# Expert output biases moved into the middle of the expert loop, and the last expert turn written out with two embedding products in it

### What does this kernel compute?

```python
def moe(h, w_router, b_router, w_gate_up, b_gate_up, w_down, b_down):
    logits = h @ w_router + b_router
    topv, topi = lax.top_k(logits, 4)          # 4 of 32 experts for each row
    gates = jax.nn.softmax(topv, axis=-1)
    ...
    def expert_block(args):
        xb, e = args
        gu = xb @ w_gate_up[e] + b_gate_up[e]  # 1024 -> 2048
        g, u = gu[:, :1024], gu[:, 1024:]
        g = jnp.minimum(g, 7.0)
        u = jnp.clip(u, -7.0, 7.0)
        glu = g * jax.nn.sigmoid(1.702 * g)
        return ((u + 1.0) * glu) @ w_down[e] + b_down[e]
    # each row: the sum of its experts' outputs, times their gates

def first_block(x, p, ...):
    ...
    x = x + moe(rmsnorm(x, g_ffn), ...)
    gate = jax.nn.sigmoid(rmsnorm(x, g_ple) @ w_ple_gate)
    x = x + (p @ w_ple_proj) * gate            # p: 256 x 256
    return rmsnorm(x, g_final)
```

### What does the change do?

The loops of TensorE and ScalarE are split behind group 4 (turn 16), and the gates' transposes and the bias products stand in the gap, in the bank of selT. The last group of TensorE and VectorE is written out behind the loop. In its last turn nothing is gathered for a turn that doesn't follow; in the place of the two gathers stand the first two of the four embedding products, which read ring buffer 0. Behind the last scatter only the other two are left.

```diff
-        with pe.Fori(0, groups_n) as group:
+        def turns_pe(group, final=False):
             for turn in range(GROUP):
                 it = group * GROUP + turn
+                ending = final and turn == GROUP - 1
...
-                pe.wait_ge(*k.at("sel_ready", it + 2))
-                b, full = turn_claim(pe, ("gather", 0), it)
-                gather_turn(b, 0).then_inc(full, 1)
-                transposed(1, it)
-                b, full = turn_claim(pe, ("gather", 1), it)
-                gather_turn(b, 1).then_inc(full, 1)
+                if not ending:
+                    pe.wait_ge(*k.at("sel_ready", it + 2))
+                    b, full = turn_claim(pe, ("gather", 0), it)
+                    gather_turn(b, 0).then_inc(full, 1)
+                    transposed(1, it)
+                    b, full = turn_claim(pe, ("gather", 1), it)
+                    gather_turn(b, 1).then_inc(full, 1)
+                else:
+                    turn_evacuated(pe, ("rows", 0), it)
+                    with k.inside("ple"):
+                        ple_proj_pe(k, pe, 0, 0)
+                    transposed(1, it)
+                    with k.inside("ple"):
+                        ple_proj_pe(k, pe, 0, 1)
...
-        for half in range(2):
-            turn_evacuated(pe, ("gather", half), turns)
-        b, full = k.claim(pe, ("gateT",))
+
+        with pe.Fori(0, BIAS_GROUP) as group:
+            turns_pe(group)
+        turn_evacuated(pe, ("selT",), BIAS_GROUP * GROUP)
+        b, full = k.bank[TURN_KEYS["selT",]], k.sem("gateT_turned")
         pe.wait_ge(*k.at("gate_ready", 1))
         for t in range(NT):
             last = nc.tensor.transpose(b[0:E, t * P:(t + 1) * P], gate[:, t, 0:E], k.c("ident"))
         last.then_inc(full, 1)
-        k.evacuated(pe, ("gateT",))
+        pe.wait_ge(*k.at("gateT_copied", 1))
         pe.wait_ge(*k.at("b_loaded", 16 * (ROUNDS + 1)))
         for t in range(NT):
             for v in range(2):
                 nc.tensor.matmul(k.bank[4 + 2 * t + v][:, :], gateT[0:E, t, :], b_down[0:E, v * 512:(v + 1) * 512], start=False, stop=False)
+        with pe.Fori(BIAS_GROUP, last_one) as group:
+            turns_pe(group)
+        turns_pe(last_one, final=True)
...
+        with act.Fori(0, BIAS_GROUP) as group:
+            turns_act(group)
+        act.wait_ge(*k.at("gateT_turned", 1))
+        nc.scalar.copy(gateT[0:E], part(k.bank[TURN_KEYS["selT",]], NT, P)[0:E]).then_inc(k.sem("gateT_copied"), 1)
+        with act.Fori(BIAS_GROUP, groups_n) as group:
+            turns_act(group)
...
+        with dve.Fori(0, last_one) as group:
+            turns_dve(group)
+        turns_dve(last_one, final=True)
...
+def ple_proj_pe(k, pe, t, v):
+
+    words = PLE_WORDS[2]
+    if t + v == 0:
+        pe.wait_ge(*k.at("proj_arrived", 16))
+        pe.wait_ge(*k.at("p_loaded", 16))
+    w = k.ring[0][:, 0:words].rearrange("p (c n) -> p c n", c=2)
+    pT = k.ring[0][:, words:words + 2 * S].rearrange("p (c n) -> p c n", c=2)
+    b, full = k.claim(pe, ("proj", v, t))
+    for c in range(2):
+        last = k.nc.tensor.matmul(b[:, :], pT[:, c, t * P:(t + 1) * P], w[:, c, v * 512:(v + 1) * 512],
+                                  start=(c == 0), stop=(c == 1))
+    last.then_inc(full, 1)
```

More of the change, by code:

```diff
@@ L2022 @@
 GROUP, GROUP_UNITS = 4, 24
+BIAS_GROUP = 4
 BIG = 1e30
@@ L2071, in moe_uses @@
     uses.add(("count",), 2)
-    uses.add(("gateT",), 0)
     for t in range(NT):
@@ L2115, in turns_of, with last_group @@
         return turns, eng.value_load(groups_i[0:1, 0:1], min_val=E // GROUP, max_val=ROUNDS * E // GROUP)
+    def last_group(eng):
+        eng.wait_ge(*k.at("turns_ready", 1))
+        return eng.value_load(last_i[0:1, 0:1], min_val=E // GROUP - 1, max_val=ROUNDS * E // GROUP - 1)
     @block.sync
@@ L2119, in _ @@
         k.enter("moe")
-        sp.wait_ge(*k.at("turns_ready", 1))
-        last = sp.value_load(last_i[0:1, 0:1], min_val=E // GROUP - 1, max_val=ROUNDS * E // GROUP - 1)
+        last = last_group(sp)
         def load(group, m):
@@ L2200, in _ @@
         k.evacuated(pe, ("count",), ("rank", 1))
-        turns, groups_n = turns_of(pe)
+        last_one = last_group(pe)
         def gather_turn(b, half):
@@ L2284, in _ @@
                 nc.tensor.matmul(k.bank[4 + 2 * t + v][:, :], gateT[0:E, t, :], b_down[0:E, v * 512:(v + 1) * 512], start=False, stop=False)
+        with pe.Fori(BIAS_GROUP, last_one) as group:
+            turns_pe(group)
+        turns_pe(last_one, final=True)
         for key in (("selT",), ("y",)):
-            turn_evacuated(pe, key, turns)
+            turn_evacuated(pe, key, last_one * GROUP + GROUP)
         scatter(last=True)
@@ L2308, in _, with turns_act @@
         turns, groups_n = turns_of(act)
-        with act.Fori(0, groups_n) as group:
+        def turns_act(group):
             for turn in range(GROUP):
@@ L2321, in _ @@
                 nc.scalar.copy(y, b[:, :]).then_inc(free, 1)
-        b, free = k.filled(act, ("gateT",))
-        nc.scalar.copy(gateT[0:E], part(b, NT, P)[0:E]).then_inc(free, 1)
+        with act.Fori(0, BIAS_GROUP) as group:
[4 more added lines that the diff above has]
+            turns_act(group)
     @block.vector
@@ L2445, in _, with turns_dve @@
         dve.wait_ge(*k.at("b_loaded", 16 * (ROUNDS + 1)))
-        turns, groups_n = turns_of(dve)
-        with dve.Fori(0, groups_n) as group:
+        last_one = last_group(dve)
+        def turns_dve(group, final=False):
             for turn in range(GROUP):
                 it = group * GROUP + turn
+                ending = final and turn == GROUP - 1
                 turn_evacuated(dve, ("selT",), it)
                 select(gsel, bass.ds(it, 1), True, "gsel_ready")
-                select(sel, bass.ds(it + 1, 1), False, "sel_ready")
+                if not ending:
+                    select(sel, bass.ds(it + 1, 1), False, "sel_ready")
                 bias = bgu[:, bass.ds(it, 1), :].rearrange("p o (h j g) -> p (o h) j g", h=2, g=2)
@@ L2472, in _ @@
                     V_.tensor_tensor(acts[:, 4 * half:4 * half + 4, :], up, sig[:, half], ALU.mult).then_inc(k.sem("act_ready"), 1)
-                    take(half, *turn_filled(dve, ("gather", half), it))
-                dve.wait_ge(*k.at("act_ready", it * 2 + 2))
+                    if not ending:
+                        take(half, *turn_filled(dve, ("gather", half), it))
+                if not ending:
+                    dve.wait_ge(*k.at("act_ready", it * 2 + 2))
+        with dve.Fori(0, last_one) as group:
+            turns_dve(group)
+        turns_dve(last_one, final=True)
 PLE_SG, PLE_HT, PLE_GAINS, PLE_BOTH = 0, 2048, 4096, 6144
@@ L2516, in ple_small_sync, with ple_first_pe @@
         sp.dma_start(k.lvec[:, :], dram["lvec"][0]).then_inc(k.sem("lvec_loaded"), 16)
[L2519 to L2523, removed]
+def ple_proj_pe(k, pe, t, v):
[3 more added lines that the diff above has]
+        pe.wait_ge(*k.at("p_loaded", 16))
     w = k.ring[0][:, 0:words].rearrange("p (c n) -> p c n", c=2)
     pT = k.ring[0][:, words:words + 2 * S].rearrange("p (c n) -> p c n", c=2)
+    b, full = k.claim(pe, ("proj", v, t))
[3 more added lines that the diff above has]
+    last.then_inc(full, 1)
+def ple_first_pe(k, pe):
     for t in range(NT):
         for v in range(2):
[L2528 to L2532, removed]
+            if t:
+                ple_proj_pe(k, pe, t, v)
             b, full = k.claim(pe, ("norm", 0, t, v))
@@ L2535, in ple_first_pe @@
                 c = 4 * v + j
-                last = nc.tensor.transpose(b[:, j * P:(j + 1) * P], k.x[:, t, c * P:(c + 1) * P], k.c("ident"))
+                last = k.nc.tensor.transpose(b[:, j * P:(j + 1) * P], k.x[:, t, c * P:(c + 1) * P], k.c("ident"))
             last.then_inc(full, 1)
```

### What does the profiler show before the change?

How to read it: one execution, slowest core, us unless ns; L and a number is a source line. 1 busy time by engine, 2 the same in 40 slices (tenths; PEclk the granted TensorE clock), 3 DMA queues, 4 the chain that set the end, 5 groups by cost and what they waited for, 6 DMA issues and landing times.

```text
span 2465.0 us, 34958 instructions
## 1 busy us (share of the span) xinstructions
PE 2426.4 (98%) x13879; PEld 1715.0 (70%) x13879; DVE 924.0 (37%) x1746; ACT 887.1 (36%) x1455; POOL 1010.1 (41%) x428
## 2 busy tenths in 40 slices
PE   8999999999999999999999999999999999999999
PEld 6744444444444444468889899888888898998887
DVE  5622222222222222253238764332432378653322
ACT  6411111111111111154457634544444477425443
POOL 0000000000000000038878445788788795546986
PEclk9999999999999999999999999999999999999999
DMA  7799999999999999935555333465555553324554
GB/s 285 292 399 428 430 430 429 430 429 430 430 429 430 429 430 430 381 120 199 189 168 178 105 103 129 155 209 189 177 189 193 169 175 120 120 95 154 200 185 144
DMA packets 96703, 653.66 MB, mean 265 GB/s; under 512 B 10880, under 2 KB 13232, under 8 KB 69968
## 3 DMA queue, kind: packets, MB, share of 16 engines
q1 hardware_dynamic: 96592, 652.11, 68.1%
HBM read 651.01 MB, written 1.06 MB: 265 GB/s over the span
## 4 chain that ended last, share of the span: by engine, by line
PE 87%; DMA 9%; DVE 1%; ACT 1%; issue 1%; POOL 0%; SPq 0%; DVEq 0%; ACTq 0%
PE bank L2221 20%; PE bank L831 13%; PE bank L631 10%; PE bank L633 10%; PE bank L632 10%; PE bank L832 7%; DMA ring<-in_expert_units 5%; DMA scratch<-in_expert_units 4%; PE bank L2208 4%; PE bank L1226 3%; PE bank L2229 2%; PE bank L2551 1%; PE bank L2237 1%; PE bank L1104 1%; PE bank L1075 1%
## 5 line engine op out<-in xcount | busy, mean ns | idle before, releaser
L618 POOL TENSOR_TENSOR w_lo<-raw,w_hi 128x1024 fp32r<-128x1024 f32 (+2 forms) x424 | 1009.9, 2410 | 1442.5 <-ACT w_hi L612 1442.5
L2221 PE MATMUL bank<-ring,scratch 128*64 128x512 f32 x2304 | 514.1, 596 | 12.8 <-DMA ring<-in_expert_units 11.7
L831 PE MATMUL bank<-hT_both,w_hi 128*128 128x512 f32 x1408 | 496.2, 398 | 1.7 <-DVE hT_both L722 1.7
L612 ACT CAST w_hi<-raw 128x1024 fp32r<-128x1024 f32 (+2 forms) x424 | 421.1, 1042 | 166.6 <-PE bank L633 159.2
L832 PE MATMUL bank<-hT_both,w_lo 128*128 128x256 f32 x1408 | 394.8, 280 | 0.0
L2221 PEld LDWEIGHTS bank<-ring,scratch 128*64 128x64 f32 x2304 | 160.5, 137 | 327.6 <-issue 321.7
L831 PEld LDWEIGHTS bank<-hT_both,w_hi 128*128 128x128 f32 x1408 | 264.7, 188 | 67.0 <-issue 3.0
L2461 DVE TENSOR_TENSOR scratch<-bank,scratch 128x512 f32<-128x512 f32 x64 | 44.3, 692 | 597.3 <-PE bank L2237 593.2
L832 PEld LDWEIGHTS bank<-hT_both,w_lo 128*128 128x128 f32 x1408 | 265.9, 189 | 0.6
L909 DVE TENSOR_REDUCE scratch<-bank 128x256 f32<-128x512 f32 x88 | 60.9, 692 | 356.6 <-PE bank L832 356.6
L2221 PE MATMUL bank<-scratch 128*64 128x512 f32 x768 | 172.1, 596 | 3.1 <-DMA scratch<-in_expert_units 3.1
(11 more groups left out here) (380 smaller groups left out, 3371.9 us busy)
## 6 DMA issues: line engine op xcount, KB each, us to landing
ring<-in_expert_units SPq DMA_DIRECT2D x144, 2048.0 KB, 29.6
raw<-in_layer_halves SPq DMA_DIRECT2D x408, 512.0 KB, 3.9
scratch<-in_expert_units SPq DMA_DIRECT2D x48, 2048.0 KB, 30.5
ring<-in_first_units SPq DMA_DIRECT2D x11, 1024.0 KB, 10.4
scratch<-in_ple_units SPq DMA_DIRECT2D x2, 2048.0 KB, 11.0
raw<-in_layer_halves SPq DMA_DIRECT2D x8, 424.0 KB, 3.2
scratch<-in_norm_gains SPq DMA_DIRECT2D x6, 512.0 KB, 5.8
raw<-in_layer_halves SPq DMA_DIRECT2D x4, 384.0 KB, 3.2
```

The lines of the kernel that those rows point to most:

```text
L612: k.nc.scalar.copy(k.w[0][i % SPLIT_SLOTS][:, at], k.raw[n % RAW_SLOTS][:, 0:at.stop - at.start]).then_inc(k.shared("weights_hi"), 1)
L618: k.nc.gpsimd.tensor_tensor(k.w[1][i % SPLIT_SLOTS][:, at], k.raw[n % RAW_SLOTS][:, 0:at.stop - at.start], k.w[0][i % SPLIT_SLOTS][:, at], ...
L831: nc.tensor.matmul(bank[:, :], w[0], both, start=start, stop=False)
L2221: last = nc.tensor.matmul(b[g * SL:(g + 1) * SL, :], lhsT[:, c, :], w[:, c, g, :], start=start and c == 0, stop=stop and c == 3)
```

### How long did it take before?

| what | value |
| --- | --- |
| time, median of 3 | 2466.55 us |
| the profiled execution | 2466.87 us, span 2465.0 us |
| TensorE busy | 2426.4 us, 98% of the span |
| mean of the DMA | 265 GB/s, about 430 GB/s in most slices of the expert stage |
| granted TensorE clock, whole span | 0.999 |
| granted clock, 1038 to 1042 us | 0.50 |
| L2221, expert products, with unit buffers | 2304 + 768 matmul records |
| first row of the last turn's gathers | 1022.14 us |
| first gate product of the embedding | 1052.21 us |

### What was expected?

Weight transfers bound the expert stage's second half, TensorE the part behind the last turn. Terms summed to -1.4 us, cancelled by 1 to 2 us for a lower clock: 2466.5 us, range 2461.5 to 2471.

### Faster or slower?

Change in run time: +0.35%.

The changed kernel takes 2477.66 us (median of 6 runs, 2474.56 to 2478.17) against 2468.51 us for the kernel before (6 runs, 2465.05 to 2472.02). The ratio is 1.0035 with a 95% interval of 1.0022 to 1.0048: slower by some 8.6 us (0.0035 x 2468.51). The profiled execution took 2474.56 us, with a span of 2472.8 us against 2465.0 us.

The account below looks back on a forecast made before the run.

Parts of the forecast that it names:

- The stand: In the last turn, TensorE would stand 9.2 us where the first gather began, awaiting the projection and embeddings landing at 1031.3 us.
- The price of the lower clock: After the long wait of TensorE in the last turn, a lower clock can cost 1 to 2 us.
- What the biases and the scatter give: Behind the last turn, moving the bias block saves 6.4 us and the faster last scatter gets back 1.6 us.
- its wait for the copy of y: At the last scatter, losing the cover of the biases costs a wait of some 0.9 us.
- the later waits for weights: In the expert stage's second half, TensorE's 11.7 us of waits would swallow the biases' 6.4 us moved behind turn 16.
- The sum up to the first gate product: Last turn and tail: 9.2 + 0.9 - 6.4 - 1.6 - 3.5 = -1.4 us, cancelled by 1 to 2 us for the clock.
- The step that failed: Behind the last turn, TensorE itself bounds the expert stage with nothing beside it, so all 6.4 us of biases leave the end.
- A small step that failed too: After the biases move behind turn 16, eight buffers are loaded ahead, transfers go on and weights arrive unchanged; no separate size.
- The rival for slower: Last turn: a longer TensorE wait and a clock low through units 4 and 5, for 2472 us; slower chance 0.12.

### Why was the prediction wrong?

The prediction was no change, 2466.5 us, in a range up to 2471 us; the change made the kernel slower, 2477.66 against 2468.51 us. Point by point:

- **The main cause.** The two embedding products were moved into the last turn, ahead of their data: TensorE stands 9.40 us for the embedding's projection and p. They are issued when turn 31 has read its last unit, and p lands 26.6 us later behind the last expert weights. All that comes behind slides: the expert's down products, and with them the issue of the gate weights that take their buffers. Up to the first gate product of the embedding the stand eats what the change gains; behind it the late gate weights hold up the first layer weights, which costs another 4.2 us. With the products put back behind the last scatter, the rest of the change left as it was, the kernel took 2463.72 us (0.9986 of the kernel before); with their place kept and only the projection loaded early it took 2469.85 us (1.0014). With them waiting in the last turn, as in the changed kernel, the ratio is 1.0035.
- **The stand was foreseen.** 9.2 us were forecast and 9.40 measured. The price of the lower clock was put at 1 to 2 us, and the first product took 3.70 us, where the second, at the full clock, took 1.88. The granted clock was 0.50 at the end of the stand, which is the lower level. The Trainium skill, "TensorE: Matmul & The Clock Gate", section "What's actually happening", has an idle TensorE fall to 1.2 GHz, its lower state. The trace agrees.
- **What the biases and the scatter give was right.** The scatter fell from 3.58 to 1.99 us, and its wait for the copy of y was 0.78 us where 0.9 was forecast. In the loop the bias block cost 6.5 us where 6.4 was forecast, and the later waits for weights swallowed it as forecast: 7.53 us behind the kernel before at the scatter of turn 17, 1.04 us at that of turn 24, and 1.07 us ahead of the block. The sum up to the first gate product was forecast at -1.4 us plus 1 to 2 us for the clock, and measured at +0.5 us: from the second weight unit of the last turn to that product it is 43.9 us against 43.4.
- **The step that failed** is the statement that behind the last turn TensorE itself is the limit, "with nothing running beside it", so that the sum could end at the first gate product of the embedding. That held in the kernel before, where the chain that ended last ran through those products; in the changed kernel it runs through the landing of the layer weights. The gate weights (4 MB) can be issued only when units 4 and 5 of the last turn are read, which came 13.6 us later (1047.31 against 1033.69 us), though the first gate product came only 3.1 us later. The first layer weights stand behind them in the same queue, ScalarE casts those before it takes the first sigmoid, and its wait for them rose from 1.69 to 7.19 us. The stage from the first gate product to the layers grew by 4.2 us. With a quarter of the gate weights loaded and the rest of the changed kernel as it was, the wait was 1.68 us, the stage 36.7 us as before, and the time 2471.81 us, a ratio of 1.0015. So the term left out of the sum is about 4 us of the profile, and 0.2% (some 5 us) by the two ratios.
- **The order in the queue.** The Trainium skill, "DMA: Bandwidth & Descriptors", section "Queues, rings and completion order", says that what one sequencer issues goes to one row of rings, from which each DMA engine takes descriptors in order. The trace agrees: the three small transfers issued behind the gate weights, from 1050.07 us on, landed in that order, at 1061.1, 1062.2 and 1062.9 us, and the first cast of layer weights started at 1064.53 us. Between 1044 and 1070 us the layer weights, of 512 KB each, took a median of 10.4 us to land, and 4.7 us in the kernel before.
- **A small step that failed too** is that the weights "arrive when they did". The loop up to the second unit of the last turn took 869.3 us against 867.8. The biases are not the cause, since with them back at the end the loop still took 869.2 us. The loss comes in the group that is written out: the changed kernel is 1.03 us behind the kernel before at the scatter of turn 29, 2.19 us at that of turn 30 and 2.56 us at that of turn 31, and between 925 and 990 us TensorE waits 3.4 us for weights where the kernel before waits 2.2 us. All kernels that share the rest of the change show about 1.4 us more or above, against one profile of the kernel before; why the weights come later in that group stays open.
- **The loss was not the biases'.** With them put back behind the last turn, and the products left waiting in it, the kernel took 2478.87 us (ratio 1.0051, interval 1.0033 to 1.0069), no faster than the changed kernel. The way to the first gate product grew by 5.6 us, and the stage behind it shrank by 3.9 us, since the wait for the late layer weights hid so much. That the biases are cheaper in the loop is read from these stages; the two times are too close to show it.
- **The rival for slower was half named.** The forecast priced the way to a slower time at 2472 us, with a longer stand and a low clock through the down products. Neither came: the stand was as forecast, and the clock was 1.00 from 1038 us on, before those products began at 1040.18 us. The slower time came by another way.

### What carries over to other kernels?

Work brought forward into a gap needs its data there at the new place: read the issue and the landing of its transfer, not only its place in the order of the engine, and take that landing against the start of the row that it displaces. When a stand then slides a stage, the sum doesn't end where the engine catches up: list what is issued when the delayed buffers come free, and follow those transfers to the next engine that waits for them. Of this change the biases in the loop and the dropped gathers are worth keeping: together, with the products behind the last scatter, they gave 0.9986 of the time before. How that divides between the two was not measured.

### What did the runs show of the hardware that had not been expected?

- The bias block takes 5.45 us of matmuls in the tail of the kernel before, 3.69 us in the loop of the changed one and 3.86 us in the kernel with the biases back at the end, for the same eight records. The granted clock goes with it. In the kernel before it is at 0.50 from 1037 us on, while they run. In the other two it is 1.00 until they end and falls then (0.50 from 574 us in the changed kernel, from 1050 us in the other), though TensorE was busy while they ran. So the fall hits the work behind them: expert products of 8.76 us where the same ones take 7.04 us in the next turn, and a scatter of 3.48 us in place of 1.99. Windows of the changed kernel:

```profile
570.00:575.00 5.00, 5.00 (x12) 0.85 1.01 429
575.00:580.00 5.00, 5.00 (x22) 0.81 1.00 419
580.00:585.00 5.00, 5.00 (x24) 1.00 0.98 419
```

- A longer stand ahead of the layers was not the dearer one. TensorE stood there 2.19 us in the kernel with the products behind the last scatter, 5.11 us in the changed one and 5.47 us in the one with the projection early. The first matmuls of the layers then took 0.63 us in place of 0.40, at the lower clock, for some 6 us after the shortest stand and some 3 us after the two others. The issue of the next norm gains, 36.4 us behind the layers' first matmul in the kernel before, came 2.3, 0.8 and 1.1 us later than that. It came at 36.4 us as well in the two kernels whose clock stayed at 1.00 there. So the price of a short stand is not read from its length alone.
